# Delta rule: rows of decay and beta fetched to all partitions from device memory instead of spread by TensorE

## The edit

The cumulative decay (`sums[:, 0]`) and beta times the key factor (`beta_keys`) are stored once to device memory, as rows of 128 words; both stores write 32 x 128 single words. In level 2 of pairs one to three, ScalarE issues four transfers that read 4 rows (2 KB) to every partition, into the next pair's `q_mask` and `a_t` buffers (256 KB each in SBUF). ScalarE, VectorE then read these buffers in place of PSUM. TensorE's spreads remain for pair one alone, and key products of the next pair stand in level 4 in place of the beta spread.

```diff
+        rows = nc.dram_tensor("rows", [2, TT * 2 * GH, P], F32, kind="Internal").ap()
...
+        pair_landed = [sem("pair_landed0"), sem("pair_landed1")]
...
                         c_g.up(act.activation(e_out[:, :, :], e_out[:, :, :], ACT.Exp))
+                        act.dma_start(rows[0].rearrange("r p -> p r"), sums[:, 0].rearrange("p t d -> p (t d)"),
+                                      allow_slow_non_contiguous=True).then_inc(sem("rows_stored"), 16)
...
                 def exp_gates(n):
                     for j in range(2):
-                        act.wait_ge(sem("decay_spread"), pair_step(n, 0, j))
-                        c_e.up(act.activation(q_in[n % 2][j][:, :, :], bank4(side_bank(n, j, FIRST_DECAY)), ACT.Exp))
+                        act.wait_ge(pair_landed[j], 32 * n)
+                        c_e.up(act.activation(q_in[n % 2][j][:, :, :], q_mask[n % 2][j][:, :, :], ACT.Exp))
...
+                def fetch_pair(n):
+
+                    for j in range(2):
+                        first = 2 * GH * chunk_of(n, j) + GH * j
+                        if n > 1:
+                            act.wait_ge(sem("o_done"), 2 * (n - 2) + j + 1)
+                            act.wait_ge(sem("level_masked"), level_at(n - 2, 6, j))
+                        for part, to in ((0, q_mask[n % 2][j]), (1, a_t[n % 2][j])):
+                            act.dma_start(to[:, :, :], rows[part, None, first:first + GH, :].to_broadcast([P, GH, P])).then_inc(
+                                pair_landed[j], 16)
+
                 unit_exp(6)
                 first_decay(0)
+                act.wait_ge(sem("qk_rcol"), 1)
+                act.dma_start(rows[1].rearrange("r p -> p r"), beta_keys[:, :, :].rearrange("p t d -> p (t d)"),
+                              allow_slow_non_contiguous=True).then_inc(sem("rows_stored"), 16)
                 unit_exp(7)
...
+                        if level == 2 and n < 3:
+                            if n == 0:
+                                act.wait_ge(sem("rows_stored"), 32)
+                            fetch_pair(n + 1)
...
                 def meet_keys(n, j):
-                    if n > 0:
-                        pe.wait_ge(sem("a_steps"), a_step(n, 0, j))
-                    else:
+                    if n > 1:
+                        pe.wait_ge(sem("x_written2"), 2 * (n - 2) + j + 1)
+                    elif n == 0:
...
                             if level == 4 and n < 3:
-                                pe.wait_ge(sem("decay_args"), 2 * n + j + 1)
-                                spread_beta(n + 1, j)
-                            if level == 5 and n < 3:
                                 meet_keys(n + 1, j)
...
-                            if level == 3 and n < 3:
-                                if n > 0:
-                                    pe.wait_ge(sem("x_written2"), 2 * (n - 1) + j + 1)
-                                spread_decay(n + 1, j)
...
-                            ins = dve.tensor_scalar(arg[:, h, :], banks[side_bank(n, j, FIRST_DECAY)][:, h * P:h * P + P],
+                            ins = dve.tensor_scalar(arg[:, h, :], arg[:, h, :],
                                                     sums[:, 0, c, 4 * j + h:4 * j + h + 1], 0.0, ALU.subtract, ALU.min)
...
-                        dve.wait_ge(sem("decay_spread"), pair_step(n, 1, j))
-                        c_as.step(dve.tensor_tensor(a_t[n % 2][j][:, :, :], q_mask[n % 2][j][:, :, :],
-                                                    bank4(side_bank(n, j, FIRST_BETA)), ALU.mult))
+                        a = a_t[n % 2][j]
+                        if n == 0:
+                            dve.wait_ge(sem("decay_spread"), pair_step(0, 1, j))
+                            spread = bank4(FIRST_BETA[j])
+                        else:
+                            dve.wait_ge(pair_landed[j], 32 * n)
+                            spread = a[:, :, :]
+                        c_as.step(dve.tensor_tensor(a[:, :, :], q_mask[n % 2][j][:, :, :], spread, ALU.mult))
```

More of the change, by code:

```diff
@@ L1616, in second_mixer, with spread_decay @@
                 c_prep = Count(pe, sem("decay_spread"))
[L1618 to L1623, removed]
-                        else:
-                            pe.wait_ge(sem("second_variance"), 1)
+                def spread_decay(j):
+                    c = chunk_of(0, j)
+                    bank = banks[FIRST_DECAY[j]]
+                    if j == 0:
+                        pe.wait_ge(sem("column2_read"), 23)
+                    else:
+                        pe.wait_ge(sem("second_variance"), 1)
                     for h in range(GH):
@@ L1630, in spread_decay, with spread_beta @@
                     c_prep.up(ins)
[L1632 to L1640, removed]
+                def spread_beta(j):
+                    c = chunk_of(0, j)
+                    bank = banks[FIRST_BETA[j]]
+                    if j == 0:
+                        pe.wait_ge(sem("qk_rcol"), 1)
+                        pe.wait_ge(sem("column2_read"), 24)
+                    else:
+                        pe.wait_ge(sem("p_exp_written"), TT * 8)
                     for h in range(GH):
@@ L1770, in add_state @@
                     c_s.up(ins)
-                spread_decay(0, 0)
+                spread_decay(0)
                 spread_m(6)
@@ L1776, in second_mixer @@
                 spread_m(7)
-                spread_decay(0, 1)
+                spread_decay(1)
                 unit_scores(6, (2, 3))
-                spread_beta(0, 0)
+                spread_beta(0)
                 unit_values(6)
@@ L1782, in second_mixer @@
                 meet_keys(0, 0)
-                spread_beta(0, 1)
+                spread_beta(1)
                 unit_scores(7, (2, 3))
```

## What the kernel has to compute

```python
def _gated_delta_rule(q, k, v, g, beta):
    ...
    g = jnp.cumsum(g, axis=-1)
    incl = jnp.tril(jnp.ones((CHUNK, CHUNK), dtype=bool))
    strict = jnp.tril(jnp.ones((CHUNK, CHUNK), dtype=bool), k=-1)
    decay = jnp.exp(jnp.where(incl, g[..., :, None] - g[..., None, :], -jnp.inf))
    k_beta = k * beta[..., None]
    a_mat = jnp.where(strict, jnp.einsum("bhncd,bhnsd->bhncs", k_beta, k) * decay, 0.0)
    eye = jnp.eye(CHUNK, dtype=q.dtype)
    t_mat = lax.linalg.triangular_solve(eye + a_mat, jnp.broadcast_to(eye, a_mat.shape),
                                        left_side=True, lower=True)
    u = jnp.einsum("bhncs,bhnse->bhnce", t_mat, v * beta[..., None])
    w = jnp.einsum("bhncs,bhnsd->bhncd", t_mat, k_beta * jnp.exp(g)[..., None])
    qk = jnp.where(incl, jnp.einsum("bhncd,bhnsd->bhncs", q, k) * decay, 0.0)
    ...
```

## The kernel as it stood

| | |
|---|---|
| time, median of 3 runs | 4139.93 us (4137.62 to 4139.94) |
| profiled execution, its own time | 4135.88 us |
| its span | 4134.0 us |
| TensorE busy | 4077.5 us, 99% |
| VectorE, ScalarE, GpSimd busy | 1981.6, 1455.7, 1884.1 us |
| 2235 to 2272 us (before the levels): TensorE busy, clock | 28.16 of 37.00 us, 0.91 |
| 2272 to 2317 us (pair one's levels) | 41.31 of 45.00 us, 0.92 |
| 2317 to 2363 us (mostly pair two's) | 46.00 of 46.00 us, 1.00 |
| 2363 to 2409 us (mostly pair three's) | 46.00 of 46.00 us, 1.00 |
| 2409 to 2457 us (mostly pair four's) | 48.00 of 48.00 us, 1.00 |
| DMA share of the levels' time | 0.00 to 0.01 |

### One profiled run, no edit

One profiled execution on the slowest core, in us unless ns is written; L12 is line 12 of the kernel. 1 busy time (PEld: TensorE's weight loads), 2 busy tenths in 40 slices (PEclk: granted clock), 3 DMA queues, 4 the chain that ended last, 5 costly groups with the idle time before them and its releaser, 6 DMA issues.

```text
span 4134.0 us, 52711 instructions
## 1 busy us (share of the span) xinstructions
PE 4077.5 (99%) x19348; PEld 3377.9 (82%) x19348; DVE 1981.6 (48%) x3472; ACT 1455.7 (35%) x2192; POOL 1884.1 (46%) x1408
## 2 busy tenths in 40 slices
PE   9999999999999999999999999999999999999998
PEld 7888777888888877888777998888888888888887
DVE  3212553221220364321248453498788846666653
ACT  3222243222322234322324433333676632222222
POOL 4444334444444434444433534455433345555553
PEclk9999999999999999999999999999999999999999
DMA  3222122222222212222211002233455575555542
GB/s 133 100 101 95 72 72 92 91 102 91 94 99 102 93 63 82 92 91 102 98 72 41 1 11 103 94 144 132 174 205 204 203 249 185 191 203 193 185 170 82
DMA packets 134660, 486.47 MB, mean 118 GB/s; under 512 B 8704, under 2 KB 74496, under 8 KB 92032
## 3 DMA queue, kind: packets, MB, share of 16 engines
q1 hardware_dynamic: 49392, 351.29, 23.7%
q10 hardware_dynamic: 85136, 133.38, 9.3%
HBM read 417.54 MB, written 67.11 MB: 117 GB/s over the span
## 4 chain that ended last, share of the span: by engine, by line
PE 43%; issue 32%; POOL 21%; DVE 2%; ACT 1%; POOLq 0%; ACTq 0%; DVEq 0%
POOL w_lo L446 21%; PE bank L1139 12%; PE bank L1140 12%; PE bank L1141 12%; PE bank L1961 1%; PE bank L1714 1%; PE bank L1730 1%; PE bank L1726 1%; DVE gk L2374 0%; DVE gq L2374 0%; PE bank L1896 0%; DVE p_t L2385 0%; PE bank L1675 0%; PE bank L1573 0%; DVE p_t L2388 0%
## 5 line engine op out<-in xcount | busy, mean ns | idle before, releaser
L446 POOL TENSOR_TENSOR w_lo<-raw,w_hi 128x512 fp32r<-128x512 f32 x1324 | 1784.1, 1379 | 2118.5 <-ACT w_hi L554 2091.8
L1139 PE MATMUL bank<-h_hi,w_hi 128*128 128x512 f32 x3232 | 1271.6, 393 | 20.0 <-DVE h_lo L2088 9.8
L1140 PE MATMUL bank<-h_lo,w_hi 128*128 128x512 f32 x3232 | 1260.5, 390 | 0.0
L1141 PE MATMUL bank<-h_hi,w_lo 128*128 128x512 f32 x3232 | 1260.2, 390 | 0.0
L554 ACT ACTIVATE w_hi<-raw 128x2048 fp32r<-128x2048 f32 x331 | 633.1, 1913 | 1051.7 <-PE bank L1141 1017.9
L1139 PEld LDWEIGHTS bank<-h_hi,w_hi 128*128 128x128 f32 x3232 | 608.4, 188 | 152.3 <-POOL w_lo L446 16.3
L1141 PEld LDWEIGHTS bank<-h_hi,w_lo 128*128 128x128 f32 x3232 | 607.8, 188 | 128.2
L1140 PEld LDWEIGHTS bank<-h_lo,w_hi 128*128 128x128 f32 x3232 | 608.5, 188 | 123.7 <-issue 1.5
L1139 PE MATMUL bank<-w_mix_hi,w_hi 128*128 128x512 f32 x1024 | 398.4, 389 | 0.9 <-ACT stage L942 0.9
L1141 PE MATMUL bank<-w_mix_hi,w_lo 128*128 128x512 f32 x1024 | 398.3, 389 | 0.0
L1140 PE MATMUL bank<-w_mix_lo,w_hi 128*128 128x512 f32 x1024 | 398.3, 389 | 0.0
(11 more groups left out here) (378 smaller groups left out, 4463.4 us busy)
## 6 DMA issues: line engine op xcount, KB each, us to landing
raw<-weights SPq DMA_DIRECT2D x331, 1024.0 KB, 4.8
g_store<-g_buf ACTq DMA_DIRECT2D x8, 4096.0 KB, 18.2
g_in<-g_store ACTq DMA_DIRECT2D x32, 1024.0 KB, 5.5
s_store<-stage ACTq DMA_DIRECT2D x60, 512.0 KB, 2.9
s_in<-s_store ACTq DMA_DIRECT2D x30, 1024.0 KB, 7.5
x<-x_in SPq DMA_DIRECT2D x4, 512.0 KB, 8.0
out<-x SPq DMA_DIRECT2D x8, 256.0 KB, 2.2
keys_sb<-keys ACTq DMA_DIRECT2D x1, 1024.0 KB, 4.7
```

The source lines that it names most:

```text
L446: pool.tensor_tensor(w_lo[:, slot, cols], raw[:, slot, cols], w_hi[:, slot, cols].bitcast(F32), ALU.subtract).then_inc(lo_written, 1)
L1139: pe.matmul(out_ap, w_hi[:, slot, cols], m_hi, start=start, stop=False)
L1140: pe.matmul(out_ap, w_hi[:, slot, cols], m_lo, start=False, stop=False)
L1141: return pe.matmul(out_ap, w_lo[:, slot, cols], m_hi, start=False, stop=stop)
```

## A guess before measuring

TensorE was taken to bound the kernel where the change acts. Two pairs at 3.2 us (6.4 us) and pair one near 3.7 us made together 10 us, so 4130 us, range 4125.5 to 4137.5.

## Measured

The edit hardly moved the run time (-0.28%).

| | before | after |
|---|---|---|
| median of 8 runs each | 4137.59 us | 4125.20 us |
| lowest, highest | 4133.68, 4139.94 | 4123.69, 4129.35 |
| span of the profiled execution | 4134.0 us | 4123.5 us |
| TensorE busy | 4077.5 us | 4065.8 us |

The ratio is 0.9972 (95% interval 0.9962 to 0.9981): faster by 0.28%, 12.4 us by the medians, 7.9 to 15.7 us by the interval.

What follows compares the result with a forecast made beforehand.

Steps and rivals of the forecast that it cites:

- Pairs two and three: Levels of these pairs: 3.57 us of spreads leave TensorE, less new waiting; two preparations at full clock give 2 x 3.2 us.
- new waits: Levels 3 and 5 lose a filler, so a level waits for its own copies: 0.2 to 0.4 us a pair.
- Pair one: Preparation in pair one's levels: VectorE wait goes, updates start earlier, level 5 loses its keys filler; sum near 3.7 us.
- a wait for ScalarE's late copies: Pair one: ScalarE's late copies of that level run 2300.26 to 2301.35, so updates can start only near 2300.9.
- The updates of level 4: Pair one: updates can start near 2300.9 instead of 2303.76, a gain of 2 to 2.9 us.
- Level 5: Pair one: the key products that leave level 5 give 1.6 us more.
- the stretched spread: Pair one: the beta spread, after TensorE's 2.55 us wait for VectorE, is itself stretched to 2.79 us.
- Transfers: Four 256 KB fetches per pair, some 15 us, DMA queues almost empty; second store has about 40 us, so stays hidden.
- The feared path to a slower kernel: ScalarE held for the stores' 4,096 pieces, or late landing stops it before the second pair: 20 us lost, 4150 us.

## Review

### Why the prediction was right, and where a size was off

Some terms first. The inverse of each pair of chunks is built in six levels. In each level TensorE forms a product, ScalarE copies it out, and TensorE forms updates from the copy; side work of the pair before or after stands between. A spread is a matmul that lays one row over all partitions.

The main cause: TensorE sets the pace (busy 46.00 of 46.00 us in most of pair two's levels before the change), and the change takes 3.57 us of its work (decay spread and beta spread, 1.78 and 1.79 us) out of each of three pairs' levels. With the same matmuls put back, their results unread and the operands still fetched from device memory, 7.68 us of the 11.5 us gained were lost again, and pairs two and three went from 44.66 us back to 47.81 us, against 47.86 us before the change. That is nearly the whole of their gain. The other 3.8 us lie in pair one: a wait of TensorE for VectorE that goes, and a fall of TensorE's clock behind it. The whole stretch, from the first decay spread to the last new values, fell from 220.25 to 208.75 us, 11.5 us, and the kernel from 4137.59 to 4125.20 us.

- The forecast was 4130 us, 10 us below the 4139.93 us then known, with a range of 4125.5 to 4137.5. Later runs put the kernel before at 4137.59 us; the ratio of 0.9972 on 4139.93 gives 4128.3 us. The median of the changed kernel itself, 4125.20 us, lies 0.3 us under the range. The direction held, and so did the mechanism in the main: work leaves TensorE, and most of it leaves the time.
- Pairs two and three: forecast 3.2 us each, measured 3.20 each. Of the 3.57 us of spreads the forecast took off 0.2 to 0.4 us a pair for new waits, for ScalarE's copies in levels 3 and 5, which lose side work. The size was right and the place was not, so that the sum fits so well is partly luck: in pair two, product to product, level 3 fell from 9.19 to 7.41 us and level 5 from 8.98 to 7.21 us, nearly the full 1.79 each. The loss came in level 6, 4.93 us against 4.57 before, where TensorE waits for GpSimd, which starts the next inverse (its lines are in the last section).
- Pair one: forecast near 3.7 us, measured 5.10. This is the mis-sized part. It was right that TensorE's 2.55 us wait for VectorE would go and a wait for ScalarE's late copies, 2.35 us, take its place. The updates of level 4 start 2.57 us earlier, counted from the first decay spread (63.66 us behind it instead of 66.23); the forecast had 2 to 2.9. Level 5, which no longer holds the key products, gave 1.78 us; the forecast had 1.6. These two terms of the forecast add up to 3.6 to 4.5 us, so its 3.7 took the low end. What it left out is that before, these updates ran at a fallen clock (granted 0.82, then 0.59) and took 4.78 us, while after the change the clock stayed at 1.00 and they took 3.68, a further gain of 1.10 us. The sign was there: the first eight matmul records of these updates took 1.91 us, where 1.06 is usual, and the forecast counted only the stretched spread ahead of them. With 0.35 us lost in level 6 the terms give 2.57 + 1.10 + 1.78 - 0.35 = 5.10 us. A second trace of the kernel before showed the same fall; a kernel with the change made for pair two's preparation alone kept 1.00 and had pair one at 79.50 us. No run took away the wait for VectorE while VectorE still read the spreads from PSUM, so whether this part needs the fetches stays open.
- Moving the key products one level forward is part of the gain. With them put back in level 5 and nothing in their place, 4.66 us of the 11.5 were lost, 3.69 of them in pair one. There the wait for ScalarE grew from 2.35 to 4.13 us, but the updates behind it started no later. What cost time was the clock, 0.50 and then 0.61 behind the wait, at which the updates took 6.20 us instead of 3.68, and the key products themselves, 1.73 us in level 5.
- Transfers: forecast hidden, and so they were. The two stores of 4,096 single words landed in 17.0 and 17.5 us (forecast by a store of 4,096 runs of 1 KB that took 18.2), and held ScalarE for 0.39 and 0.38 us to issue. Fetches of 256 KB landed in 4.0 and 4.6 us (medians; 5.7 at most); four of them held ScalarE for 2.5 us, which the forecast had not priced, and it still had to wait for TensorE behind them. The feared path to a slower kernel, ScalarE held for the stores' pieces or waiting for their landing, did not occur: the second store landed about 24 us before ScalarE needed it.

### What to carry to other kernels

Where an engine has no idle time, a small operation taken off it is worth its full start-to-start time; where it waits inside a stage anyway, the same operation costs nothing, and the order of side work decides. Before removing side work, mark which slots fill a wait for another engine: in pair one the decay spread, put back, only filled a wait and cost nothing, while shifting the key products into the slot was worth more than their own length, as TensorE's clock did not fall. Data that is needed on all partitions and is small can come by a broadcast fetch from device memory when the DMA queues are nearly empty and it is known early enough: here the fetches were issued 11 to 13 us before their first use and landed within 5.7 us.

### What the runs showed of the hardware

VectorE got slower by reading SBUF in place of PSUM when GpSimd was at work. Timeline of VectorE, kernel before, the decay step and the beta step of pair three:

```profile
2349.26 2.29 DVE L2488 TENSOR_SCALAR q_mask<-bank,sums 128x128 f32<-128x128 f32 x8 [0.83 <-ACT q_in L796]
...
2357.39 1.41 DVE L2505 TENSOR_TENSOR a_t<-q_mask,bank 128x512 f32<-128x512 f32 x2
```

The same steps of the changed kernel, and what GpSimd does beside them:

```profile
2343.49 3.83 DVE L2501 TENSOR_SCALAR q_mask<-q_mask,sums 128x128 f32<-128x128 f32 x8
2343.63 2.50 POOL L492 TENSOR_TENSOR b_t<-a_t,masks 128x512 f32<-128x512 f32 x2 [4.91 <-PE bank L1734]
...
2350.63 2.38 DVE L2524 TENSOR_TENSOR a_t<-q_mask,a_t 128x512 f32<-128x512 f32 x2
2350.77 3.37 POOL L492 TENSOR_TENSOR b_t<-a_t,masks 128x512 f32<-128x512 f32 x2 [1.09 <-PE bank L1734]
...
2358.04 1.28 POOL L484 TENSOR_TENSOR inv_t<-const,inv_t 128x512 f32<-128x512 f32 x1
```

The decay step went from 2.29 to 3.83 us; over the whole trace single instructions of it took 273 to 1307 ns from SBUF and 341 to 352 ns from PSUM. The beta step went from 1.41 to 2.38 us (691 to 1651 ns each, against 686 to 689), and GpSimd's masks beside it from 2.50 to 3.37 us. In the decay step for pair two, beside which GpSimd idled, all eight instructions took 1.78 us from SBUF, less than the 2.29 us from PSUM. In the step for pair three the second and third instructions, beside GpSimd's two masks of 1.27 us, took 1.30 us each, and the others 273 to 288 ns. In the beta step one instruction of 693 ns started 0.14 us before GpSimd's masks, which then took 1.68 and 1.72 us, and the other took 1.65 us. The Trainium skill, page "GPSIMD Engine Reference", section "Specifications", says of GpSimd's SBUF interfaces that they are shared with VectorE, with contention where VectorE's instruction has two SBUF inputs or runs in a two-port mode. The beta step, now with two SBUF inputs, agrees: 686 ns grew to as much as 1651 ns. The decay step, with one tensor input from SBUF, was slowed too; whether it ran in a two-port mode no trace shows.

The late end of that GpSimd chain is what TensorE meets in level 6. Weight loads of TensorE, changed kernel:

```profile
2358.52 0.47 PEld L1722 LDWEIGHTS bank<-const,inv_t 128*128 128x128 f32 x4
2359.37 0.42 PEld L1722 LDWEIGHTS bank<-const,inv_t 128*128 128x128 f32 x4 [0.38 <-POOL inv_t L484]
```

Level 5 is also 1.79 us shorter than before, so TensorE comes earlier. With the spreads put back, one of them in level 5, GpSimd's masks were as slow (3.36 us) and level 6 took 4.57 us, as before the change: the slow masks alone do not cost TensorE anything. That GpSimd would be in time without its 0.87 us of slowing (3.37 - 2.50) is argued from these lines; no run took the contention away.

A wait of 2 to 4 us can cost TensorE's clock as well as its own length: behind waits of 2.55 and 2.54 us (two traces of the kernel before) and 4.13 us (key products back in level 5) the granted clock was down to 0.59, 0.59 and 0.50 for some microseconds, at or near the lower of its two levels, 1.2 of 2.4 GHz; behind waits of 2.35 us (the changed kernel, and the one changed for pair two alone) and 0.55 us (spreads put back) it stayed at 1.00. One long wait is not needed: ahead of pair one's first product TensorE waited 0.91, 1.61 and 0.66 us between short groups of matmuls, and the granted clock was 0.66 and then 0.50 (changed kernel, 2272 to 2274 and 2274 to 2276 us). So these rows give no limit for a single wait. The Trainium skill, page "TensorE: Matmul & The Clock Gate", section "What's actually happening", gives 1.2 GHz for the idle or cold engine; the window at 0.50 agrees.
